# A two-block transformer kernel on one core: where norm sums, constants and compression products stand

**Trace summary.** One profiled execution on the slowest core, in us unless ns is written; L12 is line 12 of the kernel. 1 busy time (PEld: TensorE's weight loads), 2 busy tenths in 40 slices (PEclk: granted clock), 3 DMA queues, 4 the chain that ended last, 5 costly groups with the idle time before them and its releaser, 6 DMA issues.

```text
span 4229.4 us, 38169 instructions
## 1 busy us (share of the span) xinstructions
PE 3550.9 (84%) x14180; PEld 2189.6 (52%) x14180; DVE 1856.8 (44%) x4250; ACT 861.5 (20%) x2014; POOL 1187.2 (28%) x1091
## 2 busy tenths in 40 slices
PE   6989899999979989997986767778997897667677
PEld 3457344444558878885772222226885783222223
DVE  1046222301163313344466666652543547666664
ACT  2053111101131102004322112211201612112111
POOL 0002000000020000000047777772000017777775
PEclk9989999999979999898999999999997999999999
DMA  5238122222204454124379999995214159999997
GB/s 183 72 126 272 50 76 73 97 72 80 72 9 130 137 142 139 50 51 119 102 280 371 377 370 378 373 380 208 81 50 112 50 189 350 369 368 380 364 375 307
DMA packets 424974, 823.15 MB, mean 195 GB/s; under 512 B 25503, under 2 KB 290901, under 8 KB 424534
## 3 DMA queue, kind: packets, MB, share of 16 engines
q0 software_dynamic: 147744, 538.77, 33.6%
q1 hardware_dynamic: 268238, 271.76, 20.6%
q10 hardware_dynamic: 8808, 10.17, 1.0%
HBM read 819.54 MB, written 4.22 MB: 195 GB/s over the span
## 4 chain that ended last, share of the span: by engine, by line
PE 61%; DMA 17%; POOL 9%; DVE 4%; issue 4%; ACT 3%; SPq 1%; ACTq 0%; DVEq 0%; POOLq 0%
PE bank L1203 11%; DMA main<-in_peer_v,ints 10%; PE bank L1357 9%; PE bank L526 7%; PE bank L2257 6%; DMA scratch<-in_peer_v,ints 6%; PE bank L1284 5%; POOL main L2480 5%; PE bank L1527 4%; POOL scratch L2480 3%; PE bank L2114 2%; PE bank L1169 2%; PE bank L2221 2%; PE bank L2134 1%; PE bank L880 1%
## 5 line engine op out<-in xcount | busy, mean ns | idle before, releaser
L2257 PE MATMUL bank<-main,scratch 128*128 128x512 f32 x1196 | 590.1, 618 | 242.5 <-DMA main<-in_peer_v,ints 221.3
L2257 PEld LDWEIGHTS bank<-main,scratch 128*128 128x128 f32 x1196 | 206.5, 191 | 623.4 <-issue 364.4
L2257 PE MATMUL bank<-scratch 128*128 128x512 f32 x788 | 386.0, 613 | 164.9 <-DMA scratch<-in_peer_v,ints 158.9
L2480 POOL DMA_INDIRECT main<-in_peer_u,ints x308 | 339.0, 1101 | 591.2 <-DVE ints L2373 498.0
L2449 DVE CUSTOM_DVE_ANT_0 main<-main 128x1024 f32<-128x1024 f32 x308 | 375.4, 1225 | 280.4 <-DMA main<-in_peer_u,ints 278.3
L1203 PE MATMUL bank<-main,ring 128*128 128x512 f32 (+1 forms) x1408 | 457.9, 488 | 6.1 <-ACT main L510 6.1
L1357 PE MATMUL bank<-xreg,ring 128*128 128x256 f32 (+1 forms) x1760 | 400.1, 385 | 7.0 <-DVE xreg L1325 7.0
L2320 ACT ACTIVATE scratch<-tables,scratch 128x128 f32<-128x128 f32 x496 | 181.5, 397 | 972.5 <-PE bank L2257 665.5
L2480 POOL DMA_INDIRECT main<-in_peer_v,ints x308 | 345.1, 1120 | 93.9 <-PE bank L2257 50.6
L1203 PEld LDWEIGHTS bank<-main,ring 128*128 128x128 f32 x1408 | 269.1, 191 | 194.9 <-issue 175.2
L1357 PEld LDWEIGHTS bank<-xreg,ring 128*128 128x128 f32 (+1 forms) x1760 | 332.4, 192 | 58.9 <-issue 12.0
(11 more groups left out here) (375 smaller groups left out, 4188.2 us busy)
## 6 DMA issues: line engine op xcount, KB each, us to landing
ring<-in_w_in SPq DMA_DIRECT2D x78, 1024.0 KB, 5.2
ring<-in_w_ada SPq DMA_DIRECT2D x48, 1024.0 KB, 5.3
ring<-in_w_up SPq DMA_DIRECT2D x44, 1024.0 KB, 5.1
ring<-in_w_out SPq DMA_DIRECT2D x16, 1024.0 KB, 5.0
ring<-in_w_down SPq DMA_DIRECT2D x16, 1024.0 KB, 4.9
ring<-in_peer_wq SPq DMA_DIRECT2D x16, 1024.0 KB, 5.3
ring<-in_nsa_ck_w SPq DMA_DIRECT2D x16, 512.0 KB, 6.3
ring<-in_nsa_cv_w SPq DMA_DIRECT2D x16, 512.0 KB, 10.7
```

What stands on the lines that cost most here:

```text
L2257: ins = pe.matmul(banks[half], k.diag[:, d % DIAGS, :], k.gather[n % slots][:, half * 512:half * 512 + 512], start=first, stop=last)
L2480: pool.indirect_dma_start(k.gather[n % slots], None, tables[table], bass.IndirectOffsetOnAxis(ap=k.expert[:, t, h * TOPK + i:h * TOPK + i ...
```

**Old kernel.**

- median of three runs: 4224.71 us
- lowest, highest: 4221.68, 4255.3 us
- the profiled execution: 4231.19 us, its span 4229.4 us
- TensorE (PE) busy: 3550.9 us, 84% of the span
- VectorE (DVE) busy: 1856.8 us, 44%
- GpSimd (POOL) busy: 1187.2 us, 28%
- ScalarE (ACT) busy: 861.5 us, 20%
- chain that ended last: PE 61%, DMA 17%, POOL 9%, DVE 4%, issue 4%, ACT 3%
- mean granted TensorE clock: 0.953 of full speed

**Computes.**

```python
def rms_norm(x, w):
    y = xf * lax.rsqrt(jnp.mean(xf * xf, axis=-1, keepdims=True) + EPS)
    return y * w

# first block, per layer
mod = c_act @ w_ada[li] + b_ada[li]            # shift, scale and gate of both sub-layers
x = x + g1 * (concat(attention, recurrence, fourier)(modulate(rms_norm(x, norm1_w), sh1, sc1) @ w_in) @ w_out)
x = x + g2 * conv_ffn(modulate(rms_norm(x, norm2_w), sh2, sc2), w_up, conv_w, conv_b, w_down)
# between the blocks: rms_norm(x, final_norm_w)

# second block, per layer
u = rmsnorm(x, ln1_w[l]);  proj = u @ w_in[l]
merged = g_a * (o_a @ w_br_a[l]) + g_b * (o_b @ w_br_b[l]) + g_c * (o_c @ w_br_c[l])
x = x + merged @ w_out[l]
x = x + peer_ffn(rmsnorm(x, ln2_w[l]), peer_wq[l], peer_subkeys[l], peer_u[l], peer_v[l])

def nsa_compress(z, pe, w1, w2):               # z: B, 256, 2 groups, 64
    chunks = z.reshape(B, 16, 16, G, dh)
    blocks = concatenate([chunks[:, 0:15], chunks[:, 1:16]], axis=2)   # 15 blocks of 32 positions
    blocks = blocks + pe
    flat = blocks.transpose(0, 3, 1, 2, 4).reshape(B, G, 15, 32 * 64)
    return gelu(flat @ w1) @ w2                # w1: 2048 x 256
```

**Change tried.** Four parts. The squares of a chunk are taken as soon as its residual is added, and its norm sum is multiplied right behind the next chunk's residual product, into ScalarE's banks in place of VectorE's. The second block's tables are loaded behind the attention of the first block's last layer; only the columns that no table of the first block uses are loaded. In the compression two neighbouring positions are stacked on the partitions (one on each half), so that a product takes both, and its weights come as plain panels. At the start, the tokens are transposed first, layer 0's constants are issued in two parts around the first five panels, layer 1's on ScalarE's queue, and the columns that only later stages read are transposed behind the first modulation products.

The new norm helpers, and their use behind the residual's products (the feed-forward's, the branches' and the expert stage's residuals have the same lines):

```diff
@@ -296,29 +331,23 @@
             cnt.next("act_bank")
 
 
-def norm_vector(dve, cnt, sem, k, src, tok, dst=None):
-
-    dst = k.xn if dst is None else dst
-    x, y = src[:, :, tok[0]:tok[1]], dst[:, :, tok[0]:tok[1]]
-    for c in range(DC):
-        dve.tensor_tensor(y[:, c, :], x[:, c, :], x[:, c, :], ALU.mult).then_inc(sem.square_chunk_ready, 1)
-    dve.wait_ge(sem.root_ready, cnt.next("root_ready"))
-    dve.nop().then_inc(sem.dve_bank_free, 1)
-    cnt.next("dve_bank")
-
-
-def norm_tensor(pe, cnt, sem, k, tok, dst=None):
-    dst = k.xn if dst is None else dst
+def square_chunks_vector(dve, sem, src, dst, tok, c, chunks=1):
+
+    x, y = src[:, c:c + chunks, tok[0]:tok[1]], dst[:, c:c + chunks, tok[0]:tok[1]]
+    dve.tensor_tensor(y, x, x, ALU.mult).then_inc(sem.square_chunk_ready, chunks)
+
+
+def norm_sum_tensor(pe, cnt, sem, k, tok, dst, c):
+
     n = tok[1] - tok[0]
-    pe.wait_ge(sem.dve_bank_free, cnt["dve_bank"] + 1)
-    bank = k.bank["dve"][cnt["dve_bank"] % BANKS]
-    k.root_banks.append(cnt["dve_bank"])
-    for c in range(DC):
-        pe.wait_ge(sem.square_chunk_ready, cnt.next("square_chunk_ready"))
-        ins = pe.matmul(bank[:, 0:n], k.ones, dst[:, c, tok[0]:tok[1]],
-                          start=(c == 0), stop=(c == DC - 1))
-    ins.then_inc(sem.dve_bank_filled, 1)
-    cnt.next("dve_bank")
+    if c == 0:
+        pe.wait_ge(sem.act_bank_free, cnt["act_bank"] + 1)
+    bank = k.bank["act"][cnt["act_bank"] % BANKS]
+    pe.wait_ge(sem.square_chunk_ready, cnt.next("square_chunk_ready"))
+    ins = pe.matmul(bank[:, 0:n], k.ones, dst[:, c, tok[0]:tok[1]], start=(c == 0), stop=(c == DC - 1))
+    if c == DC - 1:
+        ins.then_inc(sem.act_bank_filled, 1)
+        cnt.next("act_bank")
 
 
 LOG_EXP, SIGMOID_TANH, SILU, GELU = ("natural_log_exp_and_others", "sigmoid_and_others", "silu_and_others",
@@ -343,6 +372,16 @@
         cnt.next("logarithm_ready given")
     act.wait_ge(sem.logarithm_ready, cnt["logarithm_ready given"])
     act.activation(ap, ap, ACT.Exp, scale=-0.5).then_inc(sem.root_ready, 1)
+    act.wait_ge(sem.root_ready, cnt.next("root_ready given"))
+
+
+def token_root_scalar(act, cnt, sem, k, n):
+    load_tables(act, cnt, LOG_EXP)
+    act.wait_ge(sem.act_bank_filled, cnt.next("act_bank"))
+    bank = k.bank["act"][(cnt["act_bank"] - 1) % BANKS]
+    act.activation(k.rms[:, 0:n], bank[:, 0:n], ACT.Ln, bias=k.eps[:, 0:1], scale=1.0 / D).then_inc(sem.act_bank_free, 1)
+    act.wait_ge(sem.act_bank_free, BANKS + cnt["act_bank"])
+    act.activation(k.rms[:, 0:n], k.rms[:, 0:n], ACT.Exp, scale=-0.5).then_inc(sem.root_ready, 1)
     act.wait_ge(sem.root_ready, cnt.next("root_ready given"))
 
 
@@ -1172,6 +1211,9 @@
                     ins.then_inc(sem.panel_used, 1)
             ins.then_inc(sem.dve_bank_filled, 1)
             cnt.next("dve_bank")
+            if 2 * j + m > 0:
+                norm_sum_tensor(pe, cnt, sem, k, (t0, TOK), k.xn, 2 * j + m - 1)
+    norm_sum_tensor(pe, cnt, sem, k, (t0, TOK), k.xn, DC - 1)
 
 
 def residual_vector(dve, cnt, sem, k, l, gate):
@@ -1185,7 +1227,8 @@
             ins = dve.scalar_tensor_tensor(x, bank[:, s * SEQ:(s + 1) * SEQ], k.mod[l][:, gate + c, s:s + 1], x,
                                              ALU.mult, ALU.add)
         ins.then_inc(sem.dve_bank_free, 1)
-    dve.wait_ge(sem.dve_bank_free, BANKS + cnt["dve_bank"])
+        dve.wait_ge(sem.dve_bank_free, BANKS + cnt["dve_bank"])
+        square_chunks_vector(dve, sem, k.x, k.xn, (tokens_of(l), TOK), c)
 
 
 def ffn_up_tensor(pe, cnt, sem, k, l):
```

In the expert stage (two chunks at a time):

```diff
@@ -2273,6 +2325,10 @@
                                      k.ident)
         ins.then_inc(sem.dve_bank_filled, 1)
         cnt.next("dve_bank")
+        for c in range(2 * j - 2, 2 * j) if j else ():
+            norm_sum_tensor(pe, cnt, sem, k, (0, SEQ), k.xn2, c)
+    for c in range(DC - 2, DC):
+        norm_sum_tensor(pe, cnt, sem, k, (0, SEQ), k.xn2, c)
 
 
 def peer_scalar(act, cnt, sem, k, l):
@@ -2463,7 +2519,8 @@
         bank = k.bank["dve"][(cnt["dve_bank"] - 1) % BANKS]
         x = k.x2[:, 2 * j:2 * j + 2, :]
         dve.tensor_tensor(x, bank.rearrange("p (c n) -> p c n", c=2), x, ALU.add).then_inc(sem.dve_bank_free, 1)
-    dve.wait_ge(sem.dve_bank_free, BANKS + cnt["dve_bank"])
+        dve.wait_ge(sem.dve_bank_free, BANKS + cnt["dve_bank"])
+        square_chunks_vector(dve, sem, k.x2, k.xn2, (0, SEQ), 2 * j, 2)
 
 
 def peer_pool(pool, cnt, sem, k, l):
```

The compression, its weight panels and its blocks:

```diff
@@ -218,8 +218,8 @@
         for j in range(11):
             add(a["w_in_2"][l], IN_A + IN_G + j * PANEL, PANEL)
         for w in (a["nsa_ck_w1_2"][l], a["nsa_cv_w1_2"][l]):
-            for half in range(4):
-                out.append(("cmp", w, half))
+            for half in range(2):
+                add(w, 0, 256, 1024 * half, 1024)
         for j in range(4):
             add(a["w_in_2"][l], IN_A + IN_G + (11 + j) * PANEL, PANEL)
             add(a["w_br_a_2"][l], j * PANEL, PANEL)
@@ -1747,16 +1793,15 @@
         pe.wait_ge(sem.blocks_ready, cnt.next("blocks_ready"))
         pe.wait_ge(sem.act_bank_free, cnt["act_bank"] + 1)
         bank = k.bank["act"][cnt["act_bank"] % BANKS]
-        for part in range(4):
+        for half in range(2):
             pe.wait_ge(sem.panel_loaded[cnt["panel"] % RING], k.panel_value[cnt["panel"]])
             panel = k.panel(cnt.next("panel") - 1, 256)
-            for pos in range(8):
-                lpos = part * 8 + pos
-                half, at, g = lpos // 16, lpos % 16, 32 * (lpos % 4)
-                first = half * 2 * SEQ + 16 * half + at
+            for pair in range(8):
+                first, g = 1 + half * 2 * SEQ + 16 * half + 2 * pair, 32 * (pair % 4)
                 ins = pe.matmul(bank[g:g + 32, 0:256], k.zzflat[kind][:, first:first + 31 * 16 + 1:16],
-                                  panel[:, pos, :], start=(lpos < 4), stop=(lpos >= 28), skip_group_check=True)
-                if pos == 0:
+                                  panel[:, pair, :], start=(half == 0 and pair < 4), stop=(half == 1 and pair >= 4),
+                                  skip_group_check=True)
+                if pair == 0:
                     ins.then_inc(sem.panel_used, 1)
         ins.then_inc(sem.act_bank_filled, 1)
         cnt.next("act_bank")
@@ -1884,7 +1929,10 @@
             z = k.p2[rows, src, :].rearrange("p (n l) -> p n l", l=16)
             for half in range(2):
                 pe = k.pecol[rows, kind, half * 16:half * 16 + 16].unsqueeze(1).to_broadcast([64, 16, 16])
-                ins = dve.tensor_tensor(k.zz[kind][rows, half, g, :].rearrange("p (n l) -> p n l", l=16), z, pe, ALU.add)
+                for shift in range(2):
+                    first = 1 - shift + (2 * half + g) * SEQ
+                    stacked = k.zzflat[kind][shift * 64:shift * 64 + 64, first:first + SEQ]
+                    ins = dve.tensor_tensor(stacked.rearrange("p (n l) -> p n l", l=16), z, pe, ALU.add)
         ins.then_inc(sem.blocks_ready, 1)
     dve.tensor_scalar(k.cmadd, k.c2["cmp_mask"], -1.0, -NEG, ALU.add, ALU.mult).then_inc(sem.dve_done, 1)
     dve.wait_ge(sem.dve_done, cnt.next("dve_done"))
@@ -1894,7 +1942,7 @@
 
     pool.wait_ge(sem.y_ready, cnt.next("y_ready"))
     for kind in range(2):
-        pool.memset(k.zzflat[kind], 0.0)
+        pool.memset(k.zzflat[kind][:, 4 * SEQ:4 * SEQ + 16], 0.0)
     pool.memset(k.kcp, 0.0)
     pool.memset(k.vcp, 0.0)
     pool.memset(k.ew, 0.0).then_inc(sem.blocks_zeroed, 1)
```

The start (`load_rows1` issues 10 transfers of a layer, `load_rows2` 15), the load of the second tables and the boundary of the blocks:

```diff
@@ -2716,43 +2775,16 @@
...
-            load_panels(sp, cnt, sem, k)
+            k.rows1 = load_rows1(sp, sem.rows1_loaded, k, 0)
+            load_panels(sp, cnt, sem, k, 0, RING)
+            k.rows2 = load_rows2(sp, sem.rows2_loaded, k, 0)
+            load_panels(sp, cnt, sem, k, RING, len(k.panels))
@@ -2763,17 +2795,19 @@
         @block.tensor
         def _(pe):
             cnt = Counts()
-            pe.wait_ge(sem.start_loaded, k.start)
-            vectors_to_columns_tensor(pe, cnt, sem, k, packs)
+            pe.wait_ge(sem.start_loaded, 64)
             tokens_to_features_tensor(pe, cnt, sem, k, k.tokens, 4)
-            pe.wait_ge(sem.act_bank_free, BANKS + cnt["act_bank"])
+            pe.wait_ge(sem.rows1_loaded, k.rows1)
+            vectors_to_columns_tensor(pe, cnt, sem, k, packs[0:1])
+            for c in range(DC):
+                norm_sum_tensor(pe, cnt, sem, k, (0, TOK), k.xn, c)
             pe.wait_ge(sem.cond_ready, cnt.next("cond_ready"))
-            norm_tensor(pe, cnt, sem, k, (0, TOK))
             ada_tensor(pe, cnt, sem, k, 0, ADA_FIRST)
+            pe.wait_ge(sem.rows2_loaded, k.rows2)
+            pe.wait_ge(sem.rows3_loaded, k.rows1 + k.rows2)
+            vectors_to_columns_tensor(pe, cnt, sem, k, packs[1:])
             for l in range(DEPTH):
                 tok = (tokens_of(l), TOK)
-                if l > 0:
-                    norm_tensor(pe, cnt, sem, k, (0, TOK))
                 project_tensor(pe, cnt, sem, k, l)
                 lambda_tensor(pe, cnt, sem, k)
```

(118 more changed lines are left out.)

23 lines of the change are left out of this document (16 added, 7 removed).

**Estimate beforehand.** TensorE was taken to bound the first block and projections, untouched gathers the expert stages; 14 + 16 + 32 + 4 = 66 us off 4224.7 gave 4159 us, range 4138 to 4186.

**After the run.** The kernel now needs 1.6% less time.

The kernel with the whole change took 4162.09 us (median of 4 runs, 4148.71 to 4170.61), the kernel before 4223.19 us (median of 4): 61.1 us less. The ratio is 0.9844, with a 95% interval of 0.9818 to 0.987. The profiled execution took 4157.75 us, its span 4155.9 us.

What follows compares the result with a forecast made beforehand.

Steps and rivals of the forecast that it cites:

- the start: Kernel start: with 14 transfers ahead of the panels, not 54, first projection near 48 us, not 62.46; 14 us less.
- the boundary of the blocks: Between the blocks: 27.4 us from first sum to projection shrink to about 11 with tables resident; 16 us less.
- the two compressions: Compression, both layers: value-panel waits of 23.7 us, halved products, bias load starting earlier; 16 us less per layer, 32 in all.
- the norm sums: Eight places with norm sums: only idle time before the first sum shrinks, about half a microsecond each; 4 us in all.
- the last three panels setting the pace: Kernel start: arrival of the last three panels, which need freed slots, sets the pace to the projection near 48 us.
- The price of the doubled block additions: Compression: 8 block additions of 3.08 us become 16, delaying the key product by 1.5 and recurrence branch's end by 3 us.
- The danger that the forecast named: Interleaved sums wait for VectorE: all 64 stalling TensorE by 1.8 us would add 115 us, giving 4274; given little chance.

**Why the prediction was right.**

The forecast was 4159 us, between 4138 and 4186; measured were 4162.09. Its sum was 14 for the start, 16 for the boundary of the blocks, 32 for the two compressions and 4 for the norm sums, 66 us in all; 61 were measured as the difference of the medians, 66 by the ratio of the runs (0.9844, 0.9818 to 0.987). The start and the compressions came as reasoned. The boundary came out at its number by two effects that the forecast left out and that nearly cancelled, which is luck (16.3 us, of which the forecast's reasons give 13.3), and the norm sums' 4 us did not show in the time.

The main cause is that TensorE stands still for less time at three places: at the compressions for weight panels (about 36 of the 67 us that the changed stages lost in the traces), at the start for the constants (14), and between the blocks for the second tables and a serial order of work (13). With the compression changed alone the kernel took 4189.07 us against 4226.36, with the start alone 4210.42, with the whole boundary alone 4206.32 against 4229.78. With the norm sums alone it took 4226.09 against 4226.36.

- Start, 14 us forecast, with panels issued behind 14 transfers in place of 54 and the last three panels setting the pace: the first projection began at 48.47 us instead of 62.46, and at 48.65 with the start alone; in the kernels with the old start it began between 60.70 and 64.65. The last three panels do set the pace: the chain runs through a panel's load that ends at 41.22 us, before at 55.82, and takes over 9 us in both. But they go out when the modulation products begin to free slots, and in neither kernel did TensorE wait for one of the first five panels. The products began earlier (27.40 us instead of 41.73) because TensorE waits for only four loads, until 11.96 us, where it waited for the last of the 54 until 21.34, and because most of the column transposes now stand behind the products. Whether the earlier issue of the first five panels was needed for that was not tried.
- Compression, 16 us a layer forecast: 17.7 and 18.6 in the traces. The reasoning held: four plain panels fit in the ring, and TensorE's 23.7 us of waits on value panels are gone. The four panels are also half the bytes, and no run tells the two apart. With every product issued twice, so as many as before, the kernel still was 30 us faster than before, which shows that the waits carry most of it and not the number of products. Part of what the waits cost was hidden in the products between them: before, TensorE's granted clock was at its lower level (1.2 GHz, half of full speed) almost throughout from 1921 to 1940 us, and 16 products took 1.95 us, where 64 took 3.69 us at the full clock (2.4 GHz) just before. The view of the kernel before by stretch, with the granted clock third from the end:

```profile
1914.20:1918.00 3.80, 3.78 (x65) 2.39 (x64) 3.26 (x7) 3.01 (x4) 0.00 (x0) 1.00 0.42 115
1921.00:1940.00 19.00, 7.78 (x64) 2.54 (x64) 1.32 (x2) 0.22 (x1) 0.00 (x0) 0.51 1.12 249
```

  The Trainium skill ("TensorE: Matmul & The Clock Gate", section "HAM oscillation — how this bites in real kernels") describes this pattern, short bursts of products that start at the lower clock after each wait on a DMA; the 0.51 above agrees.
- The price of the doubled block additions, 3 us on the recurrence's last steps, was 3.9 (3.08 us for 8 against 6.95 for 16), and it is now what starts the bias load: VectorE's last step ended at 1889.90, and the load was issued at 1889.92. The load itself took 10.10 us on the chain instead of 8.39, while weight panels were loading as well (that these slow it isn't shown). Against the 18.6 us by which it is issued earlier both are small.
- Boundary, 16 us forecast, by bringing the stretch from the first norm sum to the projection from 27.4 us to about 11. The stretch from the last sum did come down to 10.2 (1542.05 to 1552.23). But the other seven sums had not gone: they stood in the down projection ahead of it, 0.43 us each and 3.0 in all, and over both stages together 13.3 us were won and not the 17.3 that the stretch alone shows (the rest goes with the down projection's own products, which took 79.3 us in this execution and 77.8 before). Charging nothing for the sums' new place is the step that was wrong. With the boundary changed alone, beside the old norms, 12.1 us were won, of which the early load gave 9.0 and the order 3.1 or somewhat more (the same products happened to take 1.2 us longer there). What the forecast also left out is the projection behind the boundary. Before, TensorE worked 7.7 of the 23.7 us ahead of it, and the projection began at the lower clock; after, TensorE worked 7.4 of the last 10.2 us ahead of it, and it began at the full clock. Its 272 products took 61.96 us and then 58.96. In the five kernels without the early load they took 60.6 to 62.0 us, in the three with it 58.96. With these 3.0 us the boundary was worth 16.3. The views by stretch, before and then after, with the granted clock third from the end:

```profile
1577.00:1580.50 3.50, 3.19 (x8) 2.56 (x9) 2.94 (x8) 0.00 (x0) 0.00 (x0) 0.50 1.09 186
```

```profile
1552.20:1555.50 3.30, 3.27 (x15) 2.93 (x16) 2.65 (x7) 0.25 (x1) 0.00 (x0) 1.00 0.49 125
```

- Norm sums, 4 us forecast over eight places: in the traces the output projections, the down projection of layer 0 and the branches with their norms, five of the eight places, got 3.3 us shorter together (1.7, -0.3, 0.9 and 1.0), less than two executions of one kernel differ by, and there was no difference in time when done alone (ratio 0.9995, 0.9974 to 1.0016). The sums keep their time on a TensorE that is busy there; in layer 1's output projection of the first block nothing at all was won. The danger that the forecast named, 64 sums waiting for VectorE, did not come: a chunk's products of 3.45 us leave room for 0.49 us of residual and 0.43 us of square.
- What the forecast left out: the second tables' load is issued in the same moment as the recurrence's masks, whose load landed after 7.3 us instead of 5.2 and kept VectorE waiting for 2.1 us. With the early load alone it was 7.6 and 2.3, with the boundary alone 7.2 and 2.0, and in all kernels without the early load 5.5 at most and no wait, so the cause is that load.

Between the 67 us that the changed stages show and the 61 of the medians lies no more than what executions differ by anyway: ten executions of one kernel spread over 20 to 30 us.

**What to carry to other kernels.**

Price a change by the stretches in which the busiest engine stands still, not by the work that is rearranged: moving eight sums into a stage where TensorE is busy won next to nothing, while halving a short stage's panels, so that the ring holds all of them, won 18 us a layer. When two serial pieces are pulled apart, charge the stage that now holds the moved work before counting the gap as won, and look at the granted clock of the products behind the gap: it can carry a part of what the gap costs. And when a load is moved to an earlier, quiet place, look at which other loads are issued in the same microsecond.

**What the runs showed that was not expected.**

Of two loads issued together from two engines' queues the smaller came late: the masks (896 KB, GpSimd's queue) landed after 5.2 us at the longest before, and after 7.3 us with the tables (1193 KB, ScalarE's queue) issued 0.3 us ahead. The tables themselves landed after 5.7 us, no later than a load of 1385 KB had between the blocks before (5.9 us); why only the masks' load was held up isn't shown. The Trainium skill ("DMA: Bandwidth & Descriptors", section "Queues, rings and completion order") says that each DMA engine takes turns between the queues it has work for; the trace agrees in so far as the masks' load lay between running at its own pace (5.2 us) and waiting until the tables had landed (5.7 us) before it began, which would have made 10.6 us by an estimate from these times. The masks' time to landing before (shortest, median, longest), and then, in the kernel after, the two issues, who waited for the masks, and their time to landing:

```profile
DMA to landing us min/median/max: 5.0/5.1/5.2
```

```profile
1188.80 0.37 ACTq L2877 DMA_DIRECT2D tables<-in_tables  x1
...
1189.08 0.64 POOL L1080 DMA_DIRECT2D main<-in_masks  x1 [788.66 <-DVEq L1002]
```

```profile
  DVE main L1046: 2.1, 1
...
DMA to landing us min/median/max: 5.4/6.3/7.3
```

The block additions over 64 partitions cost 0.43 us each in the stacked form (6.95 us for 16) and 0.385 before (3.08 for 8). In the new form half of the targets begin a column further on, and half lie on the other 64 partitions than their source; which of the two costs the time was not tried.
